# Third mixer's gate sums built around the opening pair's masks

## The chip, the cores and the metric

The kernel runs on one core of a Trainium2 chip. The metric is the device time of one execution in microseconds (us), smaller is better; the median of three runs is given. TensorE (PE) multiplies matrices, VectorE (DVE), ScalarE (ACT) and GpSimd (POOL) work on tiles in SBUF, SyncE (SP) issues the weight loads. The engines run on their own and meet at semaphores.

## What is computed

An encoder trunk of two layers on a (1, 256, 2048) float32 input. Each layer has three groups of mixers that read one projection of the normalised input:

```
z = rms_norm(h) @ w_in
y = concat(rwkv7(z_rw), gated_deltanet(z_gd), mlstm(z_ml))     # 8, 6 and 6 heads
h = h + y @ w_out
h = h + (silu(conv(gate)) * conv(val)) @ w_down
h = h + sigmoid(rms_norm(h) @ w_ple_gate) * (p @ w_ple_proj)
```

Of the third mixer (mlstm) this matters: from a forget gate `lf = log_sigmoid(softcap(zf + f_bias))` and an input gate `ig`, per head and direction (forward and backward), come a running sum F of `lf` along time, then `e = ig - F`, a running maximum M of e, and the row maximum `m = F + M`. The weights of the scores are exponentials of differences of e and M. Of the second mixer (gated delta net): its decay is an exponential of differences of a running sum of gates, and a triangular matrix of 128 rows, built from key products times that decay, is inverted.

## The kernel before

One program of five instruction streams, written out by hand, one per engine, with semaphores between them; the order in each stream is fixed. In a layer TensorE does the input projection (blocks), then `rw_pair` for the four head pairs of the first mixer, then a loop `for i in range(GP)` over three groups, each of one pair of heads of the second mixer and one pair of the third, and beside each group eight blocks of the output projection (`out_slot`), after which come the last eight blocks and the feed-forward. Weights pass through a ring of four slots: SyncE loads, ScalarE makes the high part `whi`, VectorE or GpSimd the low part `wlo`; for the slots of the output projection from the fourth on, SyncE first waits for `rw_done`, the first mixer's last output.

A triangular matrix is inverted in six levels (`invert`): in each, TensorE does an "x" product per direction, VectorE masks it into `XS` (the last level: copies it, L1901), TensorE does a "t" product, VectorE and ScalarE take it. Hooks put other work between these steps, on each engine: `between`, by level, and on TensorE also `inside`, by level, step and direction. `before_t` is the hook ahead of level 0's t of direction 0, `ml_pair(i, ..., stage)` the third mixer's steps.

What the change touches, from the end of the first mixer on:
- `gate_logs` on VectorE, a hook of the first mixer's last inversion. At level 4 it makes the second mixer's gate sums (L2070 to L2073), splits them in three bf16 parts (`gthirds`, L2079 to L2082), and finishes the third mixer's forget gate (L2086, L2088).
- TensorE turns the parts (`gd_rt`), the gates (`ml_rt`, into ps1 and ps6), then does the squared sums for the norms of queries and keys and the exclusive decay masks of group 0 (`decays(0)`, operands `out_h` and `grows`).
- VectorE copies the forget gate's rows, scans F (L2168), subtracts e (L2170), scans M (L2173), copies M for both directions (L2176), adds m (L2177). TensorE turns e and m back into ps6 (`ml_back`), VectorE takes them into `mgates` (L2179).
- TensorE goes on with `value_turns`, `turn_out(0)` (the first mixer's output, tile YB, 8 turns), the inclusive masks `decays(1)`, the score products (operand AR) and the key turns, then `out_slot(0, 0)`.
- VectorE, behind L2179, makes the four products AR of keys and queries with their inverse norms (L2254, L2255), masks the scores (L2243) and takes the low part `ylo` of the turned output (L2223).
- ScalarE makes the norms (tile UA), waits for L2179 for one exponential of `mgates`, then makes the exponentials of the masks, `yhi`, and copies values and keys.
- At the end of the last group VectorE does `head_squares`, a split of slot 24 (L1848), then `gd_out`, the second mixer's last output norm (L1927 to L1934), for which TensorE waits with `turn_out(GP)`.

Of the kernel before, what the change touches and what calls it, by code (L numbers as in the profile page):

```python
# [24 lines left out]
ALU = mybir.AluOpType  # L25
# [3 lines left out]
P = 128  # L29
# [6 lines left out]
def trunk(nc, x, p, norm_mix, w_in, rw_shift_mu, rw_w0, rw_w2, rw_a0, rw_a2, rw_g2, rw_k_k, rw_k_a,  # L36
# [77 lines left out]
    with ExitStack() as ctx:  # L114
        def mono(ap, k=None):
            return ap.rearrange("p a c -> p (a c)")
# [131 lines left out]
        gflat = gates[:, :, :, :].rearrange("p k t g -> p (k t g)").rearrange("p (a h) -> p a h", h=GH)  # L248
        mflat = mgates[:, :, :, :].rearrange("p k t g -> p (k t g)").rearrange("p (a h) -> p a h", h=MH)

        def pair_gates(i, row, h):
# [404 lines left out]
        def _(pe):  # L656
# [154 lines left out]
            for L in range(DEPTH):  # L811
# [226 lines left out]
                def ml_pair(i, n, n2, stage):  # L1038

                    if stage == 1:  # L1040
                        for d in range(2):
                            for h in range(2):
                                last = mm(ps[4 * d + 3][:, h * T:(h + 1) * T], ident[mh, 2 * i + h:2 * i + h + 1].to_broadcast([MH, P]),
                                          mrow[d], True, True)
                            last.then_inc(S["ml_mb"], 1)
# [23 lines left out]
                def ml_back():  # L1069
                    pe.wait_ge(S["ml_rows"], L + 1)  # L1070
                    for j, rowt in enumerate((TN[0], TT[0])):
                        rr = mono(rowt[0:MH, :, :], 4)
                        for d in range(2):
                            for t in range(NT):
                                q = (4 * j + 2 * d + t) * MH
                                last = mm(ps[6][:, q:q + MH], rr[:, d * T + t * P:d * T + (t + 1) * P], ident[0:MH, 0:MH], True, True)
                    last.then_inc(S["ml_back"], 1)
# [35 lines left out]
                for i in range(GP):  # L1113
# [36 lines left out]
                    if i == 0:  # L1150
                        ml_back()
                        value_turns()
                        pe.wait_ge(S["gd_rn"], n + 1)
                        turn_out(i)
                        inclusive_decays()
                        score_products()
                    else:
                        pe.wait_ge(S["wo_evac"], L * (GP * NO) + NO * i)
                        value_turns()
                        pe.wait_ge(S["gd_rn"], n + 1)  # L1160
                        score_products()
                        turn_out(i)
                        inclusive_decays()
                        pe.wait_ge(S["gd_ss"], L * GP + i)
# [7 lines left out]
                    def before_t():  # L1172
                        pe.wait_ge(S["gd_vtc"], n + 1)
                        pe.wait_ge(S["gd_ktc"], n + 1)

                    invert(m2, lambda d, j: scores[d][:, 2, j, :], {lv: lambda lv=lv: ml_pair(i, n, n2, lv) for lv in (1, 2, 4, 5)},
# [130 lines left out]
        def _(act):  # L1307
# [129 lines left out]
            for L in range(DEPTH):  # L1437
# [217 lines left out]
                for i in range(GP):  # L1655
# [6 lines left out]
                    if i == 0:  # L1662
                        square_logs(n, (7, 5))
                        act.drain()
                        norms()
                        act.wait_ge(S["ml_backc"], L + 1)
                        a(mgates[:, 2, :, :], mgates[:, 1, :, :], ACT.Exp, scale=-1.0).then_inc(S["ml_expm"], 1)
                    n4 = act.snap(n2 * 2)
# [20 lines left out]
                    split_out(sg, lg, 5)  # L1689
                    def between_levels(lv):  # L1690
                        ml_pair(i, n2, lv)
                        if lv == 2:
                            split_out(sg, lg, 6)
                        if lv == LEV - 2:
                            partial_out(ng, sg, 1)
                            split_out(sg, lg, 7)
# [120 lines left out]
        def _(v):  # L1817
# [125 lines left out]
            for L in range(DEPTH):  # L1943
# [106 lines left out]
                def gate_logs(lv):  # L2050
# [17 lines left out]
                    if lv == 4:  # L2068
# [4 lines left out]
                        v.tensor_tensor(gates[:, 4, :, :].rearrange("p t g -> p (t g)"), ps[5][:, 64:64 + NT * NG],  # L2073
                                        gates[:, 2, :, :].rearrange("p t g -> p (t g)"), SUB).then_inc(S["gd_cumc"], 1)
                        v.drain()
                        for m in range(3):
                            whole = grest[:, :, :, :] if m else gates[:, 0:3:2, :, :]
# [6 lines left out]
                        last.then_inc(S["gd_cumc"], 1)  # L2084
                        v.wait_ge(S["ml_ln"], L + 1)
                        v.scalar_tensor_tensor(fy, fy, 0.0, gy[:, 1, :, NM:2 * NM], MAX, ADD)  # L2086
                        v.drain()
                        v.tensor_scalar(fy, fy, -1.0, None, MUL).then_inc(S["ml_g"], 1)  # L2088

# [69 lines left out]

                v.wait_ge(S["ml_rt"], L + 1)  # L2160
                lf_r, F_r, e_r, M_r, m_r = (mono(b_[0:MH, :, :], 4) for b_ in (XS[0], XS[1], TN[0], TN[1], TT[0]))
                v.tensor_copy(lf_r, ps[6][0:MH, :])
                v.drain()

                def halves(ap):
                    return ap[:, 0:T], ap[:, T:2 * T][:, ::-1]
                for o_, i_ in zip(halves(F_r), halves(lf_r)):
                    v.tensor_tensor_scan(o_, i_, i_, 0.0, ADD, ALU.bypass)  # L2168
                v.drain()
                v.tensor_tensor(e_r, ps[1][0:MH, :], F_r, SUB)  # L2170
                v.drain()
                for o_, i_ in zip(halves(M_r), halves(e_r)):
                    v.tensor_tensor_scan(o_, i_, i_, 0.0, MAX, ALU.bypass)  # L2173
                v.drain()
                for d in range(2):
                    v.tensor_copy(mrow[d], M_r[:, d * T:(d + 1) * T])  # L2176
                v.tensor_tensor(m_r, F_r, M_r, ADD).then_inc(S["ml_rows"], 1)  # L2177
                v.wait_ge(S["ml_back"], L + 1)
                v.tensor_copy(mgates[:, 0:2, :, :].rearrange("p k t g -> p (k t g)"), ps[6][:, 0:8 * MH]).then_inc(S["ml_backc"], 1)  # L2179
                def ml_pair(i, n, n2, stage):  # L2180
# [49 lines left out]
                for i in range(GP):  # L2230
# [16 lines left out]
                    def products():  # L2247
                        for d in range(2):
                            masked_scores(d, 1)

                    v.wait_ge(S["gd_rn"], n + 1)
                    for h in range(2):
# [3 lines left out]
                    last.then_inc(S["gd_qk"], 1)  # L2256
                    if i:
                        gd_out(i - 1)
# [7 lines left out]
                    for d in range(2):  # L2266
                        v.wait_ge(S["gd_id"], n2 + (d + 1))
                        invert_start(d, scores[d][:, 2, :, :])
                    invert(m2, lambda lv: lv and ml_pair(i, n, n2, lv), products)

# [47 lines left out]
                    head_squares("gd", OT)  # L2318
                    if i == GP - 1:
                        v.wait_ge(S["lo_ready"], sl + (RING + SL_OUT + OUT_SLOTS * GP))  # L2320
                        split_lo(sl, SL_OUT + OUT_SLOTS * GP, SL_OUT + OUT_SLOTS * GP + 1)
                        gd_out(i)

# [137 lines left out]
```

## Time and profile before

| | |
|---|---|
| median of three runs | 3126.52 us (3124.45 to 3126.83) |
| the profiled execution | 3130.82 us, its span 3129.0 us |
| TensorE matmul busy | 97% of the span |
| VectorE, ScalarE, GpSimd busy | 65%, 51%, 19% |
| granted TensorE clock, mean | 0.988 of full speed |

The times of rows are microseconds from the start of the span. PE is the matmul queue, PEld the weight loads, which overlap it; a busy PE is not PE at its peak. A granted clock of 1.00 is 2.4 GHz, 0.50 is 1.2 GHz. In brackets stands how long an engine was idle ahead of a row, and what ended that. The second layer repeats the first, 1552.19 us later at the start of the stretch that is changed.

### The profile page before, as it was taken

The page shows a single profiled execution, that of the slowest core. Times are in us where ns is not written, and L with a number is a line of the kernel's source. Part 1 is how long each engine was busy: PE and PEld are TensorE (multiplying, and loading weights), DVE is VectorE, ACT ScalarE, POOL GpSimd, SP SyncE. Part 2 cuts the span into 40 slices and gives each one's busy share as a digit, 9 for nine tenths or more (in the row PEclk, how much of TensorE's full clock was granted, in tenths as well). Part 3 has the DMA queues.
Part 4 walks back from the last instruction along what each step waited for, and adds up shares of the span by engine and source line. Part 5 has one row for each costly group of instructions (what it writes and reads, how often), then busy time and mean ns, then how long its engine had stood idle before and what let it go on. Part 6 is the DMA issues. An engine that isn't in the chain of part 4 may idle for free.

```text
span 3129.0 us, 55925 instructions
## 1 busy us (share of the span) xinstructions
PE 3034.8 (97%) x20655; PEld 2599.8 (83%) x20655; DVE 2018.4 (65%) x3332; ACT 1593.5 (51%) x2697; POOL 595.9 (19%) x502
## 2 busy tenths in 40 slices
PE   8999998999999999999999999989999999999998
PEld 7899887778888888888788998877788888888886
DVE  5775555776777777545568756557767777765554
ACT  5555653446555555444455556434465555544444
POOL 3000352440221222000000004533401222120000
PEclk9999998999999999999999999999999999999999
DMA  6666101115565656666556661021356656566654
GB/s 208 177 185 190 59 3 60 62 63 178 178 194 181 192 178 196 218 194 192 162 182 179 187 177 44 2 67 56 101 176 188 194 182 194 187 209 207 192 184 151
DMA packets 265226, 479.21 MB, mean 153 GB/s; under 512 B 17314, under 2 KB 81148, under 8 KB 264380
## 3 DMA queue, kind: packets, MB, share of 16 engines
q1 hardware_dynamic: 265020, 476.48, 49.1%
q8 instruction: 127, 2.08, 0.3%
q14 instruction: 79, 0.65, 0.1%
HBM read 474.32 MB, written 2.10 MB: 152 GB/s over the span
## 4 chain that ended last, share of the span: by engine, by line
PE 83%; issue 6%; DVE 4%; POOLq 2%; POOL 2%; ACT 1%; DVEq 1%; SPq 0%; DMA 0%; ACTq 0%
PE ps L665 82%; PE ps L669 1%; POOLq L555 1%; DVE wlo L1848 1%; DVE upair L1861 0%; POOLq L543 0%; DVE H L1880 0%; POOL KB L532 0%; POOL scores L464 0%; DVE TN L2278 0%; POOLq L566 0%; DVE XS L1898 0%; POOL KB L540 0%; POOL H L607 0%; ACT whi L1311 0%
## 5 line engine op out<-in xcount | busy, mean ns | idle before, releaser
L1848 DVE TENSOR_TENSOR wlo<-ring,whi 128x1024 fp32r<-128x1024 f32 (+4 forms) x909 | 1091.3, 1216 | 693.6 <-ACT whi L1311 686.7
L665 PE MATMUL ps<-upair,whi 128*128 128x512 f32 x4032 | 1414.5, 395 | 6.1 <-DVE upair L1861 5.5
L1311 ACT ACTIVATE whi<-ring 128x1024 fp32r<-128x1024 f32 (+4 forms) x947 | 940.7, 1003 | 801.7 <-PE ps L665 750.0
L665 PE MATMUL ps<-upair,wlo 128*128 128x256 f32 x4032 | 1131.0, 281 | 0.0
L665 PEld LDWEIGHTS ps<-upair,whi 128*128 128x128 f32 x4032 | 756.7, 188 | 184.1 <-issue 6.0
L665 PEld LDWEIGHTS ps<-upair,wlo 128*128 128x128 f32 x4032 | 762.7, 189 | 0.3 <-issue 0.2
L665 PE MATMUL ps<-whi,upair 128*128 128x390 f32 (+2 forms) x1280 | 367.5, 364 | 0.0
L647 POOL TENSOR_TENSOR YB<-YB 128x1024 f32<-128x1024 f32 x22 | 125.2, 5693 | 837.7 <-DVE YB L1871 837.7
L665 PE MATMUL ps<-whi,ghi 128*128 128x512 f32 x704 | 274.4, 390 | 0.0
L665 PE MATMUL ps<-whi,glo 128*128 128x512 f32 x704 | 274.0, 389 | 0.0
L665 PE MATMUL ps<-wlo,ghi 128*128 128x512 f32 x704 | 273.9, 389 | 0.0
L665 PEld LDWEIGHTS ps<-whi,upair 128*128 128x128 f32 x1280 | 237.0, 188 | 24.4 <-issue 4.6
L665 PE MATMUL ps<-wlo,upair 128*128 128x390 f32 (+2 forms) x640 | 230.3, 360 | 0.0
L529 POOL TENSOR_TENSOR YB<-YB 128x256 f32<-128x256 f32 x8 | 6.4, 805 | 954.6 <-PE ps L665 926.6
L665 PEld LDWEIGHTS ps<-whi,glo 128*128 128x128 f32 x704 | 132.1, 188 | 27.4
L665 PEld LDWEIGHTS ps<-whi,ghi 128*128 128x128 f32 x704 | 132.1, 188 | 27.4
L665 PEld LDWEIGHTS ps<-wlo,ghi 128*128 128x128 f32 x704 | 132.2, 188 | 27.2
L665 PEld LDWEIGHTS ps<-wlo,upair 128*128 128x128 f32 x640 | 120.4, 188 | 11.5 <-issue 1.9
L601 POOL TENSOR_TENSOR wlo<-ring,whi 128x1024 fp32r<-128x1024 f32 x38 | 90.4, 2378 | 133.9 <-DVE wlo L1848 93.6
L665 PE MATMUL ps<-whi,yhi 128*128 128x512 f32 x256 | 108.7, 424 | 5.9 <-DVE ylo L2223 3.0
L1311 ACT ACTIVATE TN<-ps 128x256 f32<-128x256 f32 (+1 forms) x140 | 52.7, 383 | 110.3 <-DVE TN L1907 74.0
L665 PEld LDWEIGHTS ps<-TN,scores 64*64 64x64 f32 x2464 | 87.2, 138 | 24.4 <-issue 16.8
(318 smaller groups left out, 3477.1 us busy)
## 6 DMA issues: line engine op xcount, KB each, us to landing
ring<-in_w_up_dram SPq DMA_DIRECT2D x352, 512.0 KB, 3.9
ring<-in_w_down_dram SPq DMA_DIRECT2D x176, 512.0 KB, 4.2
ring<-in_w_in_dram SPq DMA_DIRECT2D x128, 384.0 KB, 3.5
ring<-in_w_out_dram SPq DMA_DIRECT2D x64, 512.0 KB, 3.6
ring<-in_w_ple_gate_dram SPq DMA_DIRECT2D x64, 512.0 KB, 4.3
ring<-in_w_in_dram SPq DMA_DIRECT2D x51, 512.0 KB, 4.3
ring<-in_w_in_dram SPq DMA_DIRECT2D x64, 390.0 KB, 3.4
ring<-in_w_in_dram SPq DMA_DIRECT2D x32, 396.0 KB, 3.5
```

The lines of the kernel that those rows point to most:

```text
L529: pool.tensor_tensor(ch[:, 4, :], ch[:, 1, :], ch[:, 3, :], ALU.mult)
L555: pool.drain().then_inc(S["rw_masked"], 1)
L601: pool.tensor_tensor(wlo[:, slot % RING, :, :], ring[:, slot % RING, :, :], whi[:, slot % RING, :, :].bitcast(F32), ALU.subtract).then_inc ...
L647: pool.tensor_tensor(up_buf(0), up_buf(0), up_buf(1), ALU.mult)
L665: return pe.matmul(o_, a, b, start=start, stop=stop, skip_group_check=True)
L669: return pe.transpose(o_, a, ident[0:n, 0:n])
L1311: return act.activation(o_, i_, f, **kw)
L1848: v.tensor_tensor(wlo[:, slot % RING, :, 0:w], ring[:, slot % RING, :, 0:w], whi[:, slot % RING, :, 0:w].bitcast(F32), SUB).then_inc(S["lo ...
```

## The change

The third mixer's sums leave their place ahead of group 0 and are interleaved with that group's work on VectorE: F, e and one of the two maximum scans ahead of the products AR, the other scan and the sums behind them. e and m move from TN[0] and TT[0] to KB[0] and KB[1]; since KB holds the squares, VectorE waits for their reader (`gd_ssq`). TensorE's `ml_back` moves from its place ahead of `value_turns` into `before_t` of group 0's inversion, its products become transposes, and its bank ps3 instead of ps6; VectorE takes the result at the end of level 0 (`ml_taken`), ScalarE's exponential moves to level 0 as well, and TensorE waits for the copy (`ml_backc`) ahead of stage 1. The score products of group 0 stand ahead of `turn_out(0)` and the inclusive masks. In `gate_logs` the split into three parts moves from level 4 to level 5, behind the last copy of the inversion. In the last group `gd_out` stands ahead of the split of slot 24.

```diff
+        e_rows, m_rows = (KB[d][0:MH, :, :].rearrange("p k t -> p (k t)") for d in range(2))
...
                     if stage == 1:
+                        pe.wait_ge(S["ml_backc"], L + 1)
...
                 def ml_back():
                     pe.wait_ge(S["ml_rows"], L + 1)
-                    for j, rowt in enumerate((TN[0], TT[0])):
-                        rr = mono(rowt[0:MH, :, :], 4)
+                    for j, rowt in enumerate((e_rows, m_rows)):
                         for d in range(2):
                             for t in range(NT):
                                 q = (4 * j + 2 * d + t) * MH
-                                last = mm(ps[6][:, q:q + MH], rr[:, d * T + t * P:d * T + (t + 1) * P], ident[0:MH, 0:MH], True, True)
+                                last = turn(ps[3][:, q:q + MH], rowt[:, d * T + t * P:d * T + (t + 1) * P])
...
                     if i == 0:
-                        ml_back()
                         value_turns()
-                        pe.wait_ge(S["gd_rn"], n + 1)
+                        score_products()
                         turn_out(i)
                         inclusive_decays()
-                        score_products()
...
                     def before_t():
                         pe.wait_ge(S["gd_vtc"], n + 1)
                         pe.wait_ge(S["gd_ktc"], n + 1)
+                        if i == 0:
+                            ml_back()
...
-                        act.wait_ge(S["ml_backc"], L + 1)
-                        a(mgates[:, 2, :, :], mgates[:, 1, :, :], ACT.Exp, scale=-1.0).then_inc(S["ml_expm"], 1)
...
                     def between_levels(lv):
+                        if i == 0 and lv == 0:
+                            act.wait_ge(S["ml_backc"], L + 1)
+                            a(mgates[:, 2, :, :], mgates[:, 1, :, :], ACT.Exp, scale=-1.0).then_inc(S["ml_expm"], 1)
...
                                         gates[:, 2, :, :].rearrange("p t g -> p (t g)"), SUB).then_inc(S["gd_cumc"], 1)
+                        v.wait_ge(S["ml_ln"], L + 1)
+                        v.scalar_tensor_tensor(fy, fy, 0.0, gy[:, 1, :, NM:2 * NM], MAX, ADD)
                         v.drain()
+                        v.tensor_scalar(fy, fy, -1.0, None, MUL).then_inc(S["ml_g"], 1)
+                    if lv == 5:
                         for m in range(3):
...
                         last.then_inc(S["gd_cumc"], 1)
-                        v.wait_ge(S["ml_ln"], L + 1)
-                        v.scalar_tensor_tensor(fy, fy, 0.0, gy[:, 1, :, NM:2 * NM], MAX, ADD)
-                        v.drain()
-                        v.tensor_scalar(fy, fy, -1.0, None, MUL).then_inc(S["ml_g"], 1)
...
+                def ml_sums():
+                    v.wait_ge(S["ml_rt"], L + 1)
+                    v.tensor_copy(lf_r, ps[6][0:MH, :])
+                    v.drain()
+                    for o_, i_ in zip(halves(F_r), halves(lf_r)):
+                        v.tensor_tensor_scan(o_, i_, i_, 0.0, ADD, ALU.bypass)
+                    v.drain()
+                    v.wait_ge(S["gd_ssq"], L * GP + 1)
+                    v.tensor_tensor(e_rows, ps[1][0:MH, :], F_r, SUB)
+                    v.drain()
+
+                def ml_maxima(d):
+                    o_, i_ = halves(M_r)[d], halves(e_rows)[d]
                     v.tensor_tensor_scan(o_, i_, i_, 0.0, MAX, ALU.bypass)
...
+                def ml_ends():
+                    v.drain()
+                    for d in range(2):
+                        v.tensor_copy(mrow[d], M_r[:, d * T:(d + 1) * T])
+                    v.tensor_tensor(m_rows, F_r, M_r, ADD).then_inc(S["ml_rows"], 1)
+
+                def ml_taken():
+                    v.wait_ge(S["ml_back"], L + 1)
+                    v.tensor_copy(mgates[:, 0:2, :, :].rearrange("p k t g -> p (k t g)"), ps[3][:, 0:8 * MH]).then_inc(S["ml_backc"], 1)
+                    v.drain()
...
+                    if i == 0:
+                        ml_sums()
+                        ml_maxima(0)
                     v.wait_ge(S["gd_rn"], n + 1)
...
                     last.then_inc(S["gd_qk"], 1)
-                    if i:
+                    if i == 0:
+                        ml_maxima(1)
+                        ml_ends()
+                    else:
...
-                    invert(m2, lambda lv: lv and ml_pair(i, n, n2, lv), products)
+                    def between_levels(lv):
+                        if lv:
+                            ml_pair(i, n, n2, lv)
+                        elif i == 0:
+                            ml_taken()
+                    invert(m2, between_levels, products)
...
                     if i == GP - 1:
+                        gd_out(i)
                         v.wait_ge(S["lo_ready"], sl + (RING + SL_OUT + OUT_SLOTS * GP))
                         split_lo(sl, SL_OUT + OUT_SLOTS * GP, SL_OUT + OUT_SLOTS * GP + 1)
-                        gd_out(i)
```

## Rows read from the trace of the kernel before

**Rows 1.** The page's busy time by engine: us, share of the span, instructions.
```profile
PE 3034.8 (97%) x20655; PEld 2599.8 (83%) x20655; DVE 2018.4 (65%) x3332; ACT 1593.5 (51%) x2697; POOL 595.9 (19%) x502
```

**Rows 2.** The chain that ended last, first layer: start, us, what.
```profile
504.93 3.58 PE ps L665 x16
508.51 2.75 PE ps L669 x12
511.26 5.81 PE ps L665 x14
```

**Rows 3.** Timeline of VectorE, first mixer's last inversion: start, us, what, idle before.
```profile
481.57 0.18 DVE L2073 TENSOR_TENSOR gates<-ps,gates 128x24 f32<-128x24 f32 x1
481.84 0.19 DVE L2079 CAST gthirds<-gates 128x48 bf16<-128x48 f32 x1
...
483.03 0.17 DVE L2086 SCALAR_TENSOR_TENSOR gy<-gy 128x24 f32<-128x24 f32 x1
...
483.49 0.88 DVE L1901 COPY XS<-ps 64x256 f32<-64x256 f32 x2
...
487.26 0.80 DVE L2133 SCALAR_TENSOR_TENSOR XS<-ps,mid,headones 128x128 f32<-128x128 f32 x2 [2.16 <-PE ps L665]
```

**Rows 4.** Timeline of VectorE in the opening, first layer.
```profile
500.49 0.68 DVE L2170 TENSOR_TENSOR TN<-ps,XS 6x512 f32<-6x512 f32 x1
501.24 2.17 DVE L2173 TENSOR_TENSOR_SCAN TN<-TN 6x256 f32<-6x256 f32 x2
...
508.67 0.41 DVE L2254 TENSOR_TENSOR AR<-Z,UA 128x256 f32<-128x256 f32 x1
...
509.67 0.41 DVE L2255 SCALAR_TENSOR_TENSOR AR<-Z,UA 128x256 f32<-128x256 f32 x1
```

**Rows 5.** Timeline of ScalarE in the opening, first layer.
```profile
500.55 1.15 ACT L1311 ACTIVATE UA<-UA 128x512 f32<-128x512 f32 x2
...
508.92 2.16 ACT L1311 ACTIVATE scores<-ps,ncum 128x128 f32<-128x128 f32 x8
```

**Rows 6.** Timeline of TensorE in the opening, first layer.
```profile
499.96 0.39 PE L665 MATMUL ps<-grows,third_of 36*128 36x256 bf16 x2
504.93 1.87 PE L665 MATMUL ps<-ident,TN 6*128 6x6 f32 x8 [4.58 <-DVE TT L2177]
```

**Rows 7.** Timeline of TensorE in the opening, second layer.
```profile
2063.32 0.53 PE L665 MATMUL ps<-out_h,ident_h 128*128 128x512 bf16 x1
...
2064.74 1.99 PE L665 MATMUL ps<-AR 128*128 128x256 f32 x8
2066.57 0.60 PE L669 MATMUL ps<-ident,AR 128*128 128x128 f32 x4
```

**Rows 8.** Windows: length, busy us of each engine, granted clock, DMA share, GB/s.
```profile
494.99:519.11 24.12, 17.33 (x70) 11.68 (x69) 12.48 (x24) 10.83 (x29) 7.36 (x9) 0.72 0.32 104
2047.18:2068.78 21.60, 14.59 (x70) 10.19 (x69) 12.48 (x24) 10.95 (x29) 7.36 (x9) 0.84 0.35 116
651.75:659.37 7.62, 7.62 (x60) 5.98 (x58) 4.34 (x11) 1.23 (x4) 7.62 (x5) 0.78 0.51 162
...
2248.00:2249.00 1.00, 0.42 (x3) 0.03 (x1) 0.51 (x1) 1.00 (x3) 0.00 (x0) 0.50 0.07 27
```

**Rows 9.** Timeline of all engines at the tail, second layer.
```profile
2243.63 1.22 DVE L1848 TENSOR_TENSOR wlo<-ring,whi 128x1024 fp32r<-128x1024 f32 x1
...
2244.11 0.21 ACT L1311 ACTIVATE st<-st 128x4 f32<-128x4 f32 x1
...
2244.76 0.68 DVE L1927 TENSOR_TENSOR heads<-heads,st 128x512 f32<-128x512 f32 x1
...
2247.17 1.25 PE L669 MATMUL ps<-ident,YB 128*128 128x128 f32 x8 [2.41 <-DVE YB L1934]
```

**Rows 10.** Tile ring in the opening: ns, first and last issue; time to landing.
```profile
L388 SPq DMA_DIRECT2D ring<-in_w_out_dram x4: 372/373/373, 504.7 to 506.6; - x4
...
DMA to landing us min/median/max: 5.8/6.9/7.9
```

More of the change, by code:

```diff
@@ L2158, in _ @@
                 v.memset(V1[:, :, :, P:P + 1], 1.0)
[L2160 to L2163, printed above, removed]
+                lf_r, F_r, M_r = (mono(b_[0:MH, :, :], 4) for b_ in (XS[0], XS[1], TN[1]))
                 def halves(ap):
                     return ap[:, 0:T], ap[:, T:2 * T][:, ::-1]
-                for o_, i_ in zip(halves(F_r), halves(lf_r)):
-                    v.tensor_tensor_scan(o_, i_, i_, 0.0, ADD, ALU.bypass)
@@ L2169, in _ @@
[L2169 to L2172, printed above, removed]
-                    v.tensor_tensor_scan(o_, i_, i_, 0.0, MAX, ALU.bypass)
[L2174 to L2178, printed above, removed]
@@ L2179, in _ @@
-                v.tensor_copy(mgates[:, 0:2, :, :].rearrange("p k t g -> p (k t g)"), ps[6][:, 0:8 * MH]).then_inc(S["ml_backc"], 1)
+                def ml_sums():
[8 more added lines that the diff above has]
+                    v.drain()
```

## The prediction

> **What bounds the kernel now.** I read the page's busy table first: the matmul queue is busy 97% of the span [rows 1], so only time in which TensorE waits, works at the lower clock, or does more than it must can move the end. Everything in the diff lies in the mixers, once per layer, and there I read the chain that ended last. Between the last head pair of the first mixer and the first block of the output projection it leaves TensorE: VectorE makes the third mixer's sums, then TensorE turns them back (16 small matmuls, 3.58 us), turns 12 squares (2.75 us), and does the masks and score products (5.81 us) [rows 2]. I call this stretch the opening. It runs from the turns of the gate thirds (494.99) to the first output product (519.11). The window view gives it 24.12 us in the first layer and 21.60 us in the second; TensorE is busy for only 17.33 and 14.59 us of these, at a mean granted clock of 0.72 and 0.84 [rows 8]. In the opening TensorE stands still from about 500.35, the end of the mask products, to 504.93, 4.58 us, with the scans on VectorE named as the releaser [rows 6]. After that standstill the clock is at the lower level. The first layer's decay and score products, 14 instructions, show it: 5.81 us [rows 2] against 2063.32 to 2066.57, 3.25 us, in the second layer, where the clock was back by then [rows 7].
>
> **Part 1: decay parts a level later.** In the fourth level VectorE does the sums (the last starts 481.57), then the thirds from 481.84 on, then the tail of the third mixer's gate from 483.03, and only then the copies at 483.49 for which TensorE waits [rows 3]. With the thirds moved, the gate's tail can start at about 481.68 and the copies at 482.13. That is 1.36 us earlier. The thirds, 1.2 us, go into the gap of 2.16 us ahead of the copy at 487.26 [rows 3], which hides them; without that cover they would cost up to 1.2 us. What follows is TensorE's own work, so the whole opening starts 1.36 us sooner, at 493.63: 2.7 us over two layers.
>
> **Part 2: the opening rebuilt.** I redo the first layer with everything at the shifted times.
> - VectorE: the subtraction e of 0.68 us ended at 501.17, now 499.82 [rows 4]. It is now written over the squares; their reader on TensorE stands ahead of the masks, whose last pair began at 499.96, now 498.6 [rows 6], so the added wait is free. One of the two maximum scans (half of 2.17 us [rows 4]) ends at 500.99.
> - ScalarE's inverse norms ended at 501.70 [rows 5], now 500.34, so VectorE is the later of the two. The four query and key products took from 508.67 to 510.08 [rows 4], 1.41 us, and end at 502.44.
> - The row copies and the sum took from the scans' end, 503.41 [rows 4], to 504.93, where TensorE starts: 1.5 us. New: 502.44 plus 1.1 plus 1.5 is 505.0. Queued behind them is the first masking of scores.
> - TensorE: the masks end at 499.0, four value turns (0.60 us at the full clock [rows 7]) at 499.6 to 499.9, and then it waits until 502.5. Score products 1.83 us (2064.74 to 2066.57), eight output turns 1.05 (four take 0.60, and they overlap), the inclusive decays 1.42 us (2063.32 to 2064.74), four key turns 0.55 us [rows 7]: 502.5 + 1.83 + 1.05 + 1.42 + 0.55 is 507.35.
> - Against that: ScalarE's exponentials of the first masks, 2.16 us [rows 5], no longer stand behind the third mixer's copy and end at 502.5, long before the decays want them. Output turns reach ScalarE at 504.9; its two copies and VectorE's two low parts end at 507.0. So the first output product starts at 507.35, and TensorE's work, no longer a wait, sets it.
> That is 11.8 us before 519.11 in the first layer and, the second layer being 2.52 us shorter [rows 8], 9.2 us there: 21.0 us, in which the 2.7 of part 1 is contained.
>
> **Part 3: what comes back later.** The 16 turns of ml_back now stand in level 0 of the first inversion, between work with no wait for them to fill. At the lower clock they took 3.58 us [rows 2]. Bounds: that, and half of it at twice the clock, 1.8 us. I take 1.85, as the output block ahead of them is dense work. The other edit there, VectorE's copy with its drain (0.2 to 0.3 us) ahead of level 1, delays one mask product: 0.2 us; ScalarE's exponential of 0.22 us falls into a wait of over 1 us. The wait for this copy before the mask rows of stage 1 is over by then. Cost 2.05 us per layer, 4.1 us.
> The weights: their loads wait for the first mixer's last output, shifted only 1.4 us, while the projection moves by 12 us. The four were issued at 504.7 to 506.6 and landed 5.8 to 7.9 us after issue [rows 10], so now from about 509.2 to 513; ScalarE wants the first at 509.4 and the third at 514.7. A block 1 us late there is caught up in the GpSimd split, which is needed four levels later. I take 0; the other bound is 1 us per layer.
>
> **Part 4: the tail.** The last norm's output waited behind a split of 1.22 us from 2243.63, and began at 2244.76; its scale was ready at 2244.32 [rows 9]. So it comes 0.4 us sooner in the second layer and 0.1 in the first, where the scale came 0.3 us later. The split now runs beside TensorE's eight turns, 1.25 us [rows 9], while VectorE has nothing else to do. Gain 0.5 us.
>
> **Sum at the full clock:** 21.0 - 4.1 + 0.5 = 17.4 us.
>
> **The clock, which this leaves out.** The new opening still has a standstill of about 2.6 us. The nearest row speaks for a fall: at the tail, TensorE stood still 2.41 us and turned eight squares, and the next microsecond shows 0.50 [rows 9, 8]. But in the new opening denser work stands behind it. I take one chance in two. Price: 5.81 - 3.25 = 2.56 us, or 3.5 with the twelve turns (2.75 us low [rows 2], 1.8 high); I take 2.7, the nearer row. Over two layers and halved: 2.7 us. Second, ml_back makes the thin work of the first levels 2 us longer. In the first layer's last pair, such work ended in a fall; from 651.75 on 7.62 us ran at 0.78 [rows 8], so at most half of 3.4 us is lost. Chance 0.4, price 1.5, two layers: 1.2 us. Third, in this execution the first layer's low stretch was the longer one, and I expect a typical run to lose half of that difference less: 1.3 us. 17.4 - 2.7 - 1.2 - 1.3 = 12.2 us.
>
> A rule that bears on this: the Trainium skill, "TensorE: Matmul & The Clock Gate", Terms, says that the loss is the throttled time times one less the granted share. [...]
>
> The profiled execution took 3130.82 us (span 3129.0), the median run 3126.52, 4.3 less. I subtract from the median: 3126.5 - 12.2 = 3114.3, given as **3114 us**.
>
> **Rivals.**
> - *The clock eats most of it* (chance 0.13). It falls in both new openings (3.5 us each), and ml_back then runs at its low price (1.75 us more each) with a fall in the thin levels (1.5 us each): 17.4 - 7.0 - 6.5 = 3.9 us gain, 3122.6 us, which is within 0.2% of before. For it: the row at the tail, and 0.5 over the whole of ml_back before. Against: the openings of before had 4.58 us of standstill, not 2.6. The Trainium skill, same page, Part 4 (PE-mode transpose), says that transposes don't count as busy work the same way, and the change turns ml_back from plain products into transposes: by this rule the fall around ml_back is likely. No row here separates the two forms.
> - *The standstill isn't shortened, but moved* (chance 0.05). VectorE's order now serves the scans before the score inputs. Should a scan or the wait for the squares hold VectorE by 5 us more, TensorE waits at the score products instead; gain 17.4 - 10 = 7 us, about 3119.5, still faster. Against it: every duration in that chain is in rows 4.
> - *Slower* (chance 0.04): one mechanism. A fall in the opening isn't made good by the thin inversion levels behind it, and the lower clock holds through the output blocks. Work at half clock loses half its time; to eat 17.4 us and 6.3 more the low stretch must last 24 us in each layer. At 28 us: 28 - 17.4 = 10.6 us slower, 3137. Against: the openings of before were at the lower level for 13.5 and 6.9 us only.
> - The remaining 0.78 is the forecast's case, 3108 to 3120.
>
> **Chances.** What this kernel's measurement can tell from no change is about 0.2%, 6.3 us. The forecast's case is faster nearly always (0.77 of 0.78), the moved standstill is faster by 7 us or less, 0.04 of 0.05. That makes faster 0.81, same 0.15, slower 0.04. The range reaches from 3107 (no fall at all, 17.4 us, and 2 us for other falls that go with the shifted times) to 3121.
>
> **What will show it.** Right: from the thirds' turns to the first output product about 13.7 us in both layers; one TensorE wait of 2 to 3 us ahead of the score products, released by VectorE's product lines; level 5's copies 0.6 us behind the start of the last sum, not 1.9; ml_back inside level 0 in 1.8 us. Wrong: an opening above 17 us, a wait on key turns or landed weights ahead of the second output block, a granted clock of 0.5 through the output blocks, or ml_back above 3 us.

## The result and the profile after

The changed kernel's median is 3107.6 us of five runs (3104.97 to 3108.44), against 3126.52 us (3123.70 to 3134.55) for the kernel before: 18.9 us less. The ratio is 0.9937, 95% interval 0.9926 to 0.9949, that is 16 to 23 us, with 19.7 us in the middle. Faster was forecast, but by 12.2 us. The forecast of 3114 us was 6.4 us too high, and the time lies at the lower edge of the range of 3107 to 3121. The ratios below leave out two executions in a slower state, one of 16882 us (12 products in the standstill) and one of 4977 us (tail filled too).

The profiled execution's span is 3103.2 us, 25.8 less than before's. The windows show that 9.06 us of this lie where nothing was changed. These are windows of the changed kernel: first the opening in both layers, then the stretch from the first output product to the mask rows of stage 1 in both layers, and last the first layer's feed-forward loop (columns as in [rows 8]). I call a change of the granted clock from 1.00 to 0.50 a fall.

```profile
494.73:509.53 14.80, 11.18 (x53) 6.77 (x53) 12.49 (x23) 7.60 (x21) 8.75 (x9) 0.88 0.17 47
2024.33:2039.32 14.99, 11.26 (x54) 6.61 (x53) 12.52 (x23) 7.54 (x21) 8.87 (x9) 0.89 0.20 57
509.53:520.73 11.20, 11.05 (x163) 9.02 (x161) 7.74 (x20) 7.12 (x15) 7.91 (x5) 1.00 0.66 222
2039.32:2050.54 11.22, 11.07 (x163) 9.04 (x161) 7.80 (x20) 7.06 (x15) 7.87 (x5) 1.00 0.62 208
...
736.33:1276.28 539.95, 539.95 (x3026) 468.86 (x3025) 391.44 (x483) 285.13 (x387) 115.71 (x33) 1.00 0.61 195
```

The same loop in the kernel before:

```profile
747.44:1296.45 549.01, 549.01 (x3027) 473.37 (x3026) 381.78 (x483) 285.17 (x387) 116.37 (x33) 1.00 0.61 192
```

The openings went from 24.12 and 21.60 us [rows 8] to 14.80 and 14.99 us. The stretch behind them, with level 0 and the moved ml_back in it, grew only from 10.76 and 10.81 us to 11.20 and 11.22 us. TensorE in the changed kernel, first layer (timeline):

```profile
503.46 3.14 PE L667 MATMUL ps<-AR 128*128 128x256 f32 x8 [2.78 <-DVE AR L2272]
506.40 1.62 PE L671 MATMUL ps<-ident,YB 128*128 128x128 f32 x8
...
509.12 0.66 PE L671 MATMUL ps<-ident,AR 128*128 128x128 f32 x4
509.53 0.47 PE L667 MATMUL ps<-whi,yhi 128*128 128x512 f32 x1
...
516.63 0.66 PE L671 MATMUL ps<-ident,KB 6*128 6x6 f32 x8
517.21 1.15 PE L667 MATMUL ps<-TN,XS 64*64 64x64 f32 x32
```

The reader is to see three things. The standstill of 4.58 us [rows 6] is now 2.78 us, and its releaser is the last of the four key and query products. Output products follow the key turns without a wait. And the 16 turns of ml_back (the trace holds eight records for the sixteen) take from 516.63 to 517.21, 0.58 us, where the same work took 3.58 us [rows 2].

In the kernel before, TensorE also waited at the end of the opening, for the low part that VectorE made behind its first masking of scores:

```profile
519.11 0.50 PE L665 MATMUL ps<-whi,yhi 128*128 128x512 f32 x1 [1.38 <-DVE ylo L2223]
```

By the starts of TensorE's groups, the 9.3 us gained in the first layer's opening are 3.5 us of ml_back, which has left it, 1.8 us of the standstill, 1.4 us of this last wait, and 2.6 us by which the other groups are shorter; the granted clock was low for less of them (mean 0.88, not 0.72). In the second layer they are 3.5, 1.8 and 1.6 us, and the rest is 0.3 us the other way: there the score products of before ran at the full clock, and those of the change did not.

VectorE at the end of the first mixer's last inversion, first layer (timeline; rows that answer to [rows 3]):

```profile
482.68 0.18 DVE L2076 TENSOR_TENSOR gates<-ps,gates 128x24 f32<-128x24 f32 x1
...
483.23 0.88 DVE L1904 COPY XS<-ps 64x256 f32<-64x256 f32 x2
...
484.77 0.17 DVE L2086 CAST gthirds<-gates 128x48 bf16<-128x48 f32 x1
...
487.00 0.80 DVE L2136 SCALAR_TENSOR_TENSOR XS<-ps,mid,headones 128x128 f32<-128x128 f32 x2 [0.98 <-PE ps L667]
```

The copies now start 0.55 us behind the last sum's start, not 1.92, and the thirds have gone into the gap ahead of the state copy, of which 0.98 us is still idle.

By stages of the two profiles (us, negative is gained; two figures are those of the first and the second layer, one is both together):

| stage | forecast | measured |
|---|---|---|
| to the opening's start | -2.7 | -0.6 and -2.7 |
| openings, without falls of the clock | -18.3 | -19.2 (against 13.20 and 13.33 us, see below) |
| falls in the openings | +2.7 | +3.3 |
| openings, as measured | -15.6 | -9.3 and -6.6 |
| level 0 with ml_back | +4.1 | +0.4 and +0.4 |
| falls in the thin levels | +1.2 | +1.6 |
| tail | -0.5 | -0.3 |
| "typical run" correction | +1.3 | none seen |
| mixers | -12.2 | -17.0 |
| feed-forward, unchanged | 0 | -9.1 |

A delay of 0.3 us that was there before the changed stretch of the first layer is left out.

### The profile page after: what moved, and what is told of

It is laid out like the page before. It is cut to its first block, busy times and chain, and to the rows that moved or that the text cites. A ratio compares the mean times of both kernels' runs of the same rounds, so it can differ in the third digit from the quotient of the medians.

```text
span 3103.2 us, 55891 instructions
## 1 busy us (share of the span) xinstructions
PE 3019.7 (97%) x20639; PEld 2588.3 (83%) x20639; DVE 2027.3 (65%) x3332; ACT 1592.6 (51%) x2697; POOL 599.8 (19%) x502
## 4 chain that ended last, share of the span: by engine, by line
PE 83%; issue 6%; DVE 4%; POOLq 2%; POOL 2%; ACT 1%; DVEq 1%; SPq 0%; DMA 0%; ACTq 0%
PE ps L667 82%; PE ps L671 1%; POOLq L557 1%; DVE wlo L1851 1%; DVE upair L1864 0%; POOLq L545 0%; DVE H L1883 0%; POOL KB L534 0%; POOL scores L466 0%; DVE TN L2303 0%; POOLq L568 0%; POOL KB L542 0%; POOL H L609 0%; DVE XS L1901 0%; ACT whi L1313 0%
```

## The experiments

**The form of ml_back.** The largest error in the table is level 0 with ml_back. I tested it from both kernels.

```diff
-                                last = turn(ps[3][:, q:q + MH], rowt[:, d * T + t * P:d * T + (t + 1) * P])
+                                last = mm(ps[3][:, q:q + MH], rowt[:, d * T + t * P:d * T + (t + 1) * P], ident[0:MH, 0:MH], True, True)
```

> The change with one edit undone: ml_back's 16 small turns are plain products again, at their new place. Theory (the form sets the price: as transposes the 16 took 0.6 us where 1.85 had been forecast): as products they take about 1.8 us at the full clock, level 0 is 1.2 us longer in each layer, and the kernel 2.5 us slower than the change, about 0.9945 of the kernel before. Rival (the clock set the price: they were dear before because of the lower clock alone): 0.6 to 0.9 us again, and the same time as the change. Second rival (transposes do not count as work for the clock, so products spare a fall in the thin levels): one or two stretches at the lower clock fewer than with the change, and 1 to 3 us faster than the first theory says.

The median was 3117.45 us against 3134.43 us of before, ratio 0.9952 (0.9932 to 0.9973). The interval is too wide to tell the theories apart: the eleven times fall in three groups, 3106.7 to 3110.9, 3117.5 to 3119.8 and 3126.6 to 3129.7 us. The stages do it: from the first output product to the mask rows 12.51 and 12.50 us, 1.3 us more in each layer than with the change. Timeline of TensorE at ml_back, and the windows of the first opening and of level 0 in both layers:

```profile
515.34 1.95 PE L667 MATMUL ps<-ident,KB 6*128 6x6 f32 x16
517.22 1.15 PE L667 MATMUL ps<-TN,XS 64*64 64x64 f32 x32
```

```profile
495.02:508.23 13.21, 9.59 (x54) 5.53 (x53) 12.26 (x23) 7.58 (x22) 8.76 (x9) 1.00 0.09 25
508.23:520.74 12.51, 12.36 (x171) 10.32 (x169) 7.81 (x20) 7.16 (x15) 8.46 (x6) 1.00 0.74 248
2042.91:2055.41 12.50, 12.35 (x171) 10.30 (x169) 7.66 (x20) 7.12 (x15) 9.39 (x6) 1.00 0.67 238
```

The products take 1.88 us (515.34 to 517.22) at a granted clock of 1.00, the transposes 0.58. The form sets the price, and 1.85 us was right for the wrong form. Nothing speaks for the second rival: with products the clock fell once between the opening and the tail in each layer, twice in all, as in the first profile of the change, while the second profile of the change (below) had no such fall.

The other way round, in the kernel before:

```diff
-                                last = mm(ps[6][:, q:q + MH], rr[:, d * T + t * P:d * T + (t + 1) * P], ident[0:MH, 0:MH], True, True)
+                                last = turn(ps[6][:, q:q + MH], rr[:, d * T + t * P:d * T + (t + 1) * P])
```

> The kernel before with one part of the change: ml_back's products are transposes, at the old place. Theory of the form: 3.58 us at the lower clock become about 1.2 us, 2.3 us less in each layer, 4.7 us in all, about 0.9985 of before. Rival of the clock: no change beyond noise. If the chain behind them waits for something else, the gain is smaller than their shortening.

Median 3129.33 us against 3134.43, ratio 0.9982 (0.9967 to 0.9998). Timeline of its TensorE and windows of its openings:

```profile
505.82 0.59 PE L669 MATMUL ps<-ident,TN 6*128 6x6 f32 x4 [4.58 <-DVE TT L2177]
...
506.76 1.12 PE L669 MATMUL ps<-ident,Z 128*128 128x128 f32 x4
```

```profile
495.87:517.43 21.56, 14.65 (x61) 8.99 (x60) 12.48 (x24) 10.94 (x29) 7.36 (x9) 0.76 0.38 116
2038.60:2060.16 21.56, 14.70 (x61) 9.04 (x60) 12.47 (x24) 10.89 (x29) 7.36 (x9) 0.76 0.35 116
```

The turns took 0.94 us at the lower clock and not 3.58 (505.82 to 506.76). By the ratio about 5.6 us were won; the interval, 0.6 to 10.3 us, holds the 4.7 that were expected and much else. The opening shows 2.56 us less in the first layer and none in the second, where the clock was low for 6.8 us in the kernel before and for 10.2 us here: the two effects are mixed in one profile.

**The standstill and the clock.** Into the change:

```diff
                         value_turns()
+                        for _ in range(12):
+                            keep_busy()
                         score_products()
```

> The change, and 12 bf16 products without use (they write a bank that is free) in TensorE's standstill of 2.78 us ahead of the score products, about 1.3 us of work. Theory (the lower clock in the score products comes of that standstill): both falls are gone, score products in 1.8 us and not 2.9 to 3.5, 2.4 us faster than the change over two layers. Rival (the fall comes of the thin work around it as well): still 0.5 in the second microsecond of the score products, same time as the change.

Ratio 0.9928 (0.9905 to 0.9950); the timed runs alone can't tell this from the change's 0.9937. Both openings stayed at 1.00, and the score products took 1.83 us (505.15 to 506.98). Timeline of TensorE and windows of the openings:

```profile
502.20 1.47 PE L667 MATMUL ps<-lev,one_h 128*128 128x256 bf16 x12
505.15 1.99 PE L667 MATMUL ps<-AR 128*128 128x256 f32 x8 [1.48 <-DVE AR L2274]
```

```profile
496.41:509.61 13.20, 10.89 (x65) 6.66 (x64) 12.25 (x23) 7.57 (x21) 8.77 (x9) 1.00 0.10 26
2027.40:2040.73 13.33, 10.90 (x66) 6.67 (x65) 12.35 (x23) 7.57 (x22) 8.88 (x9) 1.00 0.14 31
```

So a fall in the opening cost 1.6 us (14.80 less 13.20) and 1.7 us (14.99 less 13.33), not the 2.7 us that were forecast at one chance in two.

The same filling with transposes, `turn(ps[3][...], ident[:, :])` ten times in place of the twelve products:

> The change with 10 transposes of the identity without use, 1.3 us, in the opening's standstill, in place of the 12 products. If transposes count as work for the clock as products do: no fall in either opening, 13.2 to 13.4 us as with products. If they don't count: the fall in the score products as with the change, 14.8 to 15.0 us.

```profile
495.10:508.31 13.21, 10.67 (x63) 6.61 (x62) 12.25 (x23) 7.57 (x22) 8.76 (x9) 1.00 0.12 24
2027.67:2040.99 13.32, 10.67 (x63) 6.62 (x62) 12.34 (x23) 7.56 (x21) 8.88 (x9) 1.00 0.11 29
```

3103.04 us in one run. Its openings are as short as with products, and at 1.00. Over all profiles with this order and these sums, five of six openings with the standstill of 2.78 us had a fall (the change twice, the change again twice, the plain products once), and none of eight with a filled one. So fp32 transposes kept the clock up in both of their openings, as products did in all six of theirs.

**The interleaving.** Again in the change:

```diff
                         ml_sums()
                         ml_maxima(0)
+                        ml_maxima(1)
+                        ml_ends()
```

(and the same two calls are dropped behind the key and query products)

> The change, but all of the third mixer's sums stand ahead of the key and query products on VectorE, as they did before. Theory (what the interleaving brings is that TensorE's standstill ends sooner): standstill 2.78 + 1.1 + 1.5 = 5.4 us, a longer stretch at the lower clock behind it, the opening 3.5 to 5 us longer in each layer, 7 to 10 us slower than the change. Rival (the sums have to be done anyway, and the masking of the scores waits for them): the opening longer by under 1 us, 2 us in all.

Median 3119.7 us against 3134.43, ratio 0.9954 (0.9938 to 0.9969). Its score products on TensorE, and its openings:

```profile
507.13 3.78 PE L667 MATMUL ps<-AR 128*128 128x256 f32 x8 [5.34 <-DVE AR L2274]
```

```profile
495.83:513.68 17.85, 11.67 (x53) 7.06 (x52) 12.38 (x23) 7.54 (x21) 7.38 (x9) 0.81 0.40 134
2030.67:2049.10 18.43, 12.14 (x54) 7.48 (x53) 12.69 (x23) 7.66 (x21) 7.49 (x9) 0.81 0.44 135
```

The standstill is 5.34 us, as worked out, and the openings are 3.05 and 3.44 us longer than with the change: 6.5 us, just under the expected 7 to 10, and far from the rival's 2. This rests on the stages alone, since the ratio's interval overlaps that of the change.

**The order on TensorE.** In the change:

```diff
-                        score_products()
+                        pe.wait_ge(S["gd_qk"], n + 1)
                         turn_out(i)
                         inclusive_decays()
+                        score_products()
```

> The change, but with the first mixer's output turned and the inclusive masks made ahead of the score products, as before; all three still wait for the key and query products. Theory (the order counts because VectorE masks the scores, takes the low part and masks again while TensorE goes on with turns and masks): the score products end 2.5 us later, VectorE's first masking with them, and the first output product, which needs the low part behind it, comes about 1.5 to 2.5 us later in each layer, opening about 16.5 us. Rival (TensorE's own work sets the first output product in either order): opening 14.8 to 15.0 us, as with the change.

One run, 3112.96 us. TensorE and GpSimd, first layer, and the openings:

```profile
504.39 1.94 PE L671 MATMUL ps<-ident,YB 128*128 128x128 f32 x8 [4.52 <-POOL YB L582]
...
508.30 3.78 PE L667 MATMUL ps<-AR 128*128 128x256 f32 x8
...
514.13 0.50 PE L667 MATMUL ps<-whi,yhi 128*128 128x512 f32 x1 [1.19 <-DVE ylo L2238]
```

```profile
503.32 0.92 POOL L582 TENSOR_TENSOR YB<-heads,sgate 128x256 f32<-128x256 f32 x1
```

```profile
493.91:514.13 20.22, 13.68 (x54) 7.83 (x53) 12.33 (x23) 10.64 (x28) 8.75 (x9) 0.75 0.37 124
2030.62:2050.96 20.34, 13.66 (x53) 7.82 (x53) 12.42 (x23) 10.64 (x28) 8.87 (x9) 0.75 0.40 123
```

The theory had the sign and missed the size: 20.2 us and not 16.5. What it counted on is there: the first output product waits 1.19 us for the low part, which VectorE makes behind its first masking, as in the kernel before; with the change no such wait is left. The releaser of the standstill names what I had not counted. The output turns wait for the first mixer's last output on GpSimd, done at 504.24, which is later than the key and query products (502.59). With the score products ahead, this wait is hidden behind them: in the change that output was done at 505.06, and TensorE came to the output turns at 506.40. In the tested order this wait makes the standstill 4.52 us, and the low clock lasts through the masks and scores.

**Part 1 alone,** the `gate_logs` hunks of the change in the kernel before:

> The kernel before with part 1 alone: the split in three parts a level later. Theory (VectorE's parts held the last level's copies by 1.36 us, and the gap behind hides them): from the last level's t products back to the standstill ahead of them 0.7 us and not 2.1 us remain, in both layers, and the copies of the second product of the pair are not late; 1.4 us per layer, 2.7 us in all, about 3128 us for an execution like the profiled one. Rival (the gap behind doesn't cover them): the state copy ahead of the second chunk is late by up to 1.2 us, nothing is won. The opening stays at 21.6 to 24.1 us.

One run, 3121.53 us; it can't be set against the kernel before, whose eleven times reach from 3124.21 to 3137.47. Timelines of TensorE and VectorE in the last inversion level, second layer, behind TensorE's line of the kernel before:

```profile
2034.82 1.12 PE L665 MATMUL ps<-TT,XS 64*64 64x64 f32 x16 [2.10 <-DVE XS L1901]
```

```profile
2024.60 1.12 PE L665 MATMUL ps<-TT,XS 64*64 64x64 f32 x16 [0.73 <-DVE XS L1901]
```

```profile
2027.89 0.80 DVE L2133 SCALAR_TENSOR_TENSOR XS<-ps,mid,headones 128x128 f32<-128x128 f32 x2 [0.98 <-PE ps L665]
```

The wait is 0.73 us where it was 2.10, 1.37 us less, in the first layer too, and the state copy still waits for TensorE. The term is right at an equal clock. That the first layer of the change won only 0.57 us goes with the clock: the low stretch that began at 473 lasted 10.2 us there and 6.8 us before, and the products ahead of this wait ran low.

**The tail filled too.** To the version with 12 products:

```diff
+                pe.wait_ge(S["gd_ss"], L * GP + GP)
+                for _ in range(14):
+                    keep_busy()
                 turn_out(GP)
+                for _ in range(8):
+                    keep_busy()
```

> The change with 12 products without use in the opening's standstill, and 14 more ahead of and 8 behind the turns at the tail, where TensorE stands still for 2.3 and 1.5 us and the lower clock lasts 6.8 us. If the lower clock at the tail is what counts there: tail from the turns to the first chunk turned back 11 us and not 13.3 to 13.5 us in each layer, 4 to 5 us faster than with the opening's filling alone. Rival (the chain there runs through GpSimd's additions into H and VectorE's low parts, which don't know TensorE's clock): the clock stays up and the stretch stays above 13 us.

Ratio 0.9911 (0.9891 to 0.9930). Its first layer's tail, from the turns to the first chunk turned back (the second layer's took 12.99 us too):

```profile
687.77:700.76 12.99, 10.40 (x52) 8.28 (x53) 10.45 (x10) 4.17 (x6) 6.58 (x2) 1.00 0.45 143
```

The clock stayed up, and yet only 0.5 us per layer came of it (13.48 and 13.50 with the change). Its chain that ended last shows why:

```profile
693.73 3.40 POOL H L609
...
697.15 2.36 DVE wlo L1858 x2
699.51 1.21 DVE H L1890 x2
```

GpSimd's addition into H and what VectorE does behind it end the tail. This is what the rival said.

**Repeats on one chip,** of the change, the kernel before and the filled version:

> The change once more, beside the kernel before and the filled version on one chip. The stages of the mixers should repeat: openings 13.2 to 15.0 us by whether the clock falls, 11.2 us from the first output product to the mask rows of stage 1. Theory (what the first pair of profiles showed beyond 17 us is the feed-forward loop, whose code is the same and which took 9 us more in one layer): the 9 us come and go between executions. Rival (they belong to the kernel before): this profile shows both layers' loops at 562 us.

> The kernel before once more, for a second profile. Theory (the slow feed-forward loop comes by chance): zero, one or two of the two layers' loops take 571 us, not the first layer's each time. Rival (it belongs to this kernel's first layer): the first layer's loop takes 571 us again. Openings 21.6 to 24.1 us.

> The filled version once more, beside the change. By the stages it should be 3.3 us faster than the change in the openings where both fall there, and 0.3 to 0.5 us per layer at the tail: 4 us, about 0.9987 of the change. If the fills cost elsewhere, less.

(The 562 and 571 us of these expectations count some 22 us of neighbouring work with the loop.) Before: median 3126.65 us; the change 3109.4 us, ratio 0.9950 (0.9933 to 0.9967); the filled version 3105.88 us, ratio 0.9936 (0.9920 to 0.9952). The change again, openings and the first feed-forward loop (the second took 539.96 us):

```profile
494.09:508.94 14.85, 11.23 (x54) 6.77 (x53) 12.43 (x23) 7.55 (x21) 8.75 (x9) 0.89 0.19 43
2036.38:2051.31 14.93, 11.19 (x54) 6.80 (x53) 12.72 (x23) 7.66 (x21) 8.88 (x9) 0.89 0.19 46
735.53:1284.54 549.01, 549.01 (x3026) 473.50 (x3025) 382.84 (x483) 285.18 (x387) 115.62 (x33) 1.00 0.61 192
```

The kernel before again, openings and first loop (the second took 539.96 us as well):

```profile
493.17:517.29 24.12, 17.51 (x70) 11.70 (x69) 12.49 (x24) 10.62 (x29) 7.36 (x9) 0.72 0.29 104
2038.83:2060.51 21.68, 14.67 (x70) 10.20 (x69) 12.49 (x24) 10.96 (x29) 7.35 (x9) 0.84 0.34 116
745.52:1285.48 539.96, 539.96 (x3026) 472.49 (x3025) 390.26 (x483) 285.12 (x387) 116.79 (x33) 1.00 0.62 195
```

The 9.05 us belong to neither kernel: this time the change has them, and the kernel before doesn't. The filled version's openings were 13.21 and 13.31 us, its tails 12.99 us: against the change on this chip 3.3 and 0.7 us less by the stages. The medians say 3.5 us, with intervals that overlap. By openings and tails it is the fastest of all versions; the timed runs alone don't settle that.

## Why the prediction missed

**The bound and the place** were right: 15.9 of the 17.0 us lie in the two openings. The shorter standstill is 1.8 us of this in each; more, 3.5 us, is ml_back, which left the opening and came back at a sixth of its price. That the interleaving and the new order both count is shown by the runs that undo them, 3.0 to 3.4 and 5.4 us in each opening.

**Part 1** was right at an equal clock, 1.37 us for 1.36 forecast (the run with it alone). In the two profiles it gave 0.6 and 2.7 us. In the first layer the low stretch ahead of it was 3.4 us longer; in the second, the kernel before had a low stretch of 3.4 us (2036.34 to 2039.75) right behind the wait of 2.10 us, and the change had none there.

**Part 2** was right to half a microsecond. Score products were to begin at 502.5 if the thirds were turned at 493.63, 8.9 us behind; they began 8.73 and 8.86 us behind. Output products were forecast at 13.7 us without a fall; filled openings and the one without a fall have 13.2 to 13.3. The weights' landing cost nothing. A cover that I had not named is the wait for the first mixer's last output, hidden only because the score products stand ahead (the run with the other order).

**Part 3 is the step that failed:** the price of ml_back at its new place. "Bounds: that, and half of it at twice the clock, 1.8 us." Between them the prediction took 1.85 us. The bounds scaled the row by the clock and kept its form, though the diff turns 16 plain fp32 products into transposes. These take 0.58 us at the full clock and 0.94 us at the lower one; level 0 grew by 0.4 us per layer and not 2.05. That is 3.2 of the 4.8 us between the forecast of 12.2 and the 17.0 us of the stages; the correction below is 1.3 more, and the other terms nearly cancel. The form was in reach: the Trainium skill, "TensorE: Matmul & The Clock Gate", Terms, says that the transpose mode is four times faster for FP32; here it was 3.2 times at the full clock (1.88 to 0.58) and 3.8 at the lower (3.58 to 0.94). From that page of the Trainium skill the prediction had taken only what throttled time costs and what transposes do to the clock.

**The clock.** Half a chance and 2.7 us per fall should have been five in six, by the six openings that had this standstill, and 1.6 us. Over two layers both make 2.7 us, so two errors cancelled, which is luck; in the first profile of the change both openings fell, 3.3 us. The fall's price was read from 14 instructions that all ran low, while here the clock was back before the output turns ended. The two openings of the change had 3.6 and 3.3 us at the lower level (14.80 us at 0.88, 14.99 at 0.89). By the rule of the Trainium skill, "TensorE: Matmul & The Clock Gate", Terms (the throttled time times one less the granted share), that costs 1.8 and 1.6 us; the measured 1.6 and 1.7 agree within 0.2. The rule of the Trainium skill, "TensorE: Matmul & The Clock Gate", Part 4 (PE-mode transpose), by which transposes don't count as busy work in the same way, lent weight to a rival with a chance of 0.13. In two filled openings here transposes held the clock as products did, and ml_back ran at 1.00 in all 18 layers that have it at the new place. A fall began 6 to 8.5 us behind its start, in the thin levels, in four of the 16 layers with transposes (one of them in the change, at 2053.81) and in one of the two with plain products; in the eight layers with ml_back at the old place none came so soon behind the opening. The thin levels' falls cost 1.6 us net for 1.2 forecast, two in the change against one before; in the repeated profiles it was none against one, so this term isn't resolved.

**The "typical run" correction of 1.3 us** had only one profile behind it. The kernel before showed 24.12 us in the first layer's opening in both of its profiles. It shouldn't have been subtracted.

**The range** holds the result by luck: its lower end, 3107, was to be reached with no fall at all, and it was reached with both openings fallen, since ml_back was cheap.

**What stays open.** The median moved by 18.9 us, the stages account for 17.0. On the chip of the repeats the medians differ by 17.3 us and the two profiles by 18.1 us outside the feed-forward loops, and both intervals hold 17. A difference of 2 us isn't resolved in runs whose feed-forward loop alone can differ by 9 us.

## What to carry to other kernels

Price a moved instruction by the form that it has after the change: turned by a plain fp32 product with an identity or by a transpose, the same tiles of 6 rows and 128 columns differed by a factor of over three. Where work is queued in front of the one product that another engine waits for, put behind it all that isn't needed there; and when reordering, look at each wait that the new order hides, not only at the one that it removes. Before explaining a difference of two profiles, compare the stages in which no instruction was changed.

## What the runs showed of the hardware

The feed-forward loop, the same instructions in every kernel, took either 539.94 to 539.97 us or 549.01 us: five of 26 loops in 13 profiles were the longer ones, in either layer and in five of the programs, at a granted clock of 1.00 in both. It isn't one stall. The longer loop loses its time in the products with upair, which come first; the rest of the loop, from the first product with ghi on, took the same time in the change and in the kernel before:

```profile
1208.25:1276.28 68.03, 68.03 (x302) 56.28 (x301) 40.00 (x41) 30.73 (x36) 10.88 (x3) 1.00 0.68 230
```

```profile
1228.41:1296.45 68.04, 68.04 (x303) 56.27 (x302) 38.37 (x40) 30.74 (x36) 11.62 (x3) 1.00 0.66 223
```

Ahead of that the loops took 471.92 and 480.97 us. From 800 to 850 us, which lies there in both, the two profiles show these groups (engine, names, count, busy us, mean ns). The change:

```profile
L667 PE MATMUL ps<-upair,whi 128*128 128x512 f32 x145 | 50.3, 393 | 0.0
```

The kernel before:

```profile
L665 PE MATMUL ps<-upair,whi 128*128 128x512 f32 x143 | 50.6, 399 | 0.0
```

The mean product is a little slower, and that makes 1.9% over the products with upair and 1.7% over the loop. What makes a loop long wasn't found. The three groups of times in the run with plain products lie about as far apart as no, one and two long loops would put them, but only one execution of each version has a trace, so this isn't shown.
